# A decoder layer on eight cores: leaving out the repeated products of TensorE in the two norms of the tail

## The chip, the cores and the metric

The kernel runs as one program on all 8 cores of a Trainium2 chip. Each core has TensorE (PE, with its weight loads shown as PEld), VectorE (DVE), ScalarE (ACT), GpSimd (POOL) and SyncE (SP), which issues most of the DMAs. The metric is the device time in microseconds (us) of the slowest core; a smaller one is better.

## The reference, cut to what matters

One layer with 1024 tokens and a model width of 1024. The last three of its steps are the subject here: the mixer's output goes through layer norm 2, a SwiGLU block with a hidden width of 2816 and layer norm 3 follow, and a gated embedding is added at the end.

```python
h = _layer_norm(ALPHA * h + 0.5 * _swiglu(h, ffn1_w_in[i], ffn1_w_out[i]), ln1_g[i], ln1_b[i])
mix = _token_mix(h, positions, w_mix_in[i], lower_bounds[i], hgrn_norm_g[i],
                 w_proj_attn[i], w_proj_hgrn[i], w_mix_out[i])
h = _layer_norm(ALPHA * h + mix, ln2_g[i], ln2_b[i])
h = _layer_norm(ALPHA * h + 0.5 * _swiglu(h, ffn2_w_in[i], ffn2_w_out[i]), ln3_g[i], ln3_b[i])
h = h + jax.nn.sigmoid(h @ ple_w_gate[i]) * (p[i] @ ple_w_proj[i])
```

All of it is in 32-bit floats. The kernel makes a product of two such matrices from three matrix multiplications, of the high parts, and of each high part with the other's low part.

## The kernel before, in words

Each core owns 128 of the 1024 tokens. The tail (`tail_block`) works on these 128 rows alone, and streams the weights of the projections through a ring of units of 128 x 1024, each of 512 KB. SyncE loads a unit. ScalarE splits off its high part (L2345), VectorE its low part (L2351), and TensorE multiplies with it. `tail_schedule` gives the order of the units: the projections of the mixer ("hgrn", then "mix"), the embedding ("embed"), the SwiGLU block ("in" and "out", in steps), and the gate ("gate").

The tail has two norms, layer norm 2 (n = 0, after the "mix" units) and layer norm 3 (n = 1, after the last "out" units). In each the sums lie in two PSUM banks, one for each half of the 1024 columns. VectorE takes the statistics of each half (L2588) and joins them (L2590); ScalarE makes the deviation (L2503); VectorE its reciprocal (L2592) and the first two quarters of the normalized row, `xn` (L2594), ScalarE the other two (L2506). TensorE transposes `xn` in four pairs of 128 x 128 blocks (`turn_norm`, L2708), each pair after the quarter that it reads. ScalarE then makes the high part of the next product's stationary operand, `T_hi` (L2510), and VectorE the low part, `T_lo` (L2603, L2607). Between its share of `xn` and of `T_lo`, VectorE splits two units of weights in the first norm and one in the second (`meanwhile`).

At the head of `turn_norm` TensorE repeats one product, `T_hi[:, 0, :]` with `T_hi[:, four(0), :]`, `WARM_NORM[n]` times (L2721): 10 times in the first norm and 11 times in the second. The result goes to the bank `NORMED[n][0]`, is read by nobody, and is written over by the first transposes. The repeats have no wait and signal nothing. TensorE works through its instructions in order, so they stand between the last real product before the norm and the first transpose.

Behind the first norm TensorE does the six products of one "embed" unit, which need no normalized row, and then the "in" units, which wait for `T_hi` and, for their third product (L2679), for `T_lo`. Behind the second norm come the "gate" units at once. A further loop of repeated products, of zeros, at the start of the kernel (`WARM_START`, L1050) isn't touched.

## Time and profile before

| | |
|---|---|
| median of the runs | 1341.68 us |
| lowest run | 1340.33 us |
| profiled execution | 1340.59 us |
| span of its slowest core (core 6), first to last instruction | 1338.1 us |
| spans of the eight cores | 1337.1 to 1338.1 us |
| TensorE busy, slowest core | 1323.9 us |
| VectorE, ScalarE, GpSimd busy | 718.1, 580.2, 369.9 us |
| mean granted clock of TensorE, per core | 0.999 to 1.000 |

Times inside the profile count from the first instruction of the span. A granted clock of 1.00 is 2.4 GHz, one of 0.50 is 1.2 GHz; the mean over a stretch can lie between. A matmul's duration in the timeline runs to the modelled end of its pipeline, so the durations of neighbours overlap: how often a product can be issued is read from the distance of their starts. Idle time stands in brackets behind an instruction with the instruction that ended it.

### The profile page before, as it was taken

The page shows a single profiled execution, that of the slowest core. Times are in us where ns is not written, and L with a number is a line of the kernel's source. Part 1 is how long each engine was busy: PE and PEld are TensorE (multiplying, and loading weights), DVE is VectorE, ACT ScalarE, POOL GpSimd, SP SyncE. Part 2 cuts the span into 40 slices and gives each one's busy share as a digit, 9 for nine tenths or more (in the row PEclk, how much of TensorE's full clock was granted, in tenths as well). Part 3 has the DMA queues.
Part 4 walks back from the last instruction along what each step waited for, and adds up shares of the span by engine and source line. Part 5 has one row for each costly group of instructions (what it writes and reads, how often), then busy time and mean ns, then how long its engine had stood idle before and what let it go on. Part 6 is the DMA issues. An engine that isn't in the chain of part 4 may idle for free.

```text
span 1338.1 us, 17289 instructions; the slowest of 8 cores (1337.1 to 1338.1 us)
## 1 busy us (share of the span) xinstructions
PE 1323.9 (99%) x6607; PEld 1103.0 (82%) x6607; DVE 718.1 (54%) x952; ACT 580.2 (43%) x881; POOL 369.9 (28%) x277
## 2 busy tenths in 40 slices
PE   9999999999999999999999999999999999999997
PEld 7888888888888888888887988989888888877886
DVE  5945444544454255668675324324543443289986
ACT  5433333333334133367775323223532121377875
POOL 0665556555654004202005423222122100010000
PEclk9999999999999999999999999999999999999999
DMA  7232233223323897688965213113611113489993
GB/s 223 71 117 77 66 95 95 79 64 95 95 73 101 214 262 193 161 243 216 284 189 155 80 40 119 50 61 95 185 48 48 32 48 95 126 270 332 335 334 112
DMA packets 67056, 186.59 MB, mean 139 GB/s; under 512 B 8224, under 2 KB 18336, under 8 KB 66976
## 3 DMA queue, kind: packets, MB, share of 16 engines
q1 hardware_dynamic: 65536, 180.78, 45.2%
q10 hardware_dynamic: 1440, 4.72, 1.3%
q8 instruction: 53, 0.87, 0.3%
q14 instruction: 27, 0.22, 0.1%
HBM read 173.42 MB, written 12.06 MB: 139 GB/s over the span
## 4 chain that ended last, share of the span: by engine, by line
PE 93%; DVE 4%; ACT 1%; DMA 1%; issue 0%; POOL 0%; SPq 0%; ACTq 0%; DVEq 0%
PE bank L1285 23%; PE bank L161 19%; PE bank L162 19%; PE bank L163 19%; PE bank L2675 2%; PE bank L2679 2%; PE bank L2676 2%; DVE hT_lo L2351 1%; PE bank L2278 1%; PE bank L2265 1%; DVE w_lo L2351 1%; DMA w_raw<-in_units 1%; PE bank L2239 1%; PE bank L1688 1%; PE bank L253 1%; PE bank L1706 1%
## 5 line engine op out<-in xcount | busy, mean ns | idle before, releaser
L144 DVE TENSOR_TENSOR w_lo<-w_raw,w_hi 128x1024 fp32r<-128x1024 f32 x104 | 132.1, 1275 | 141.0 <-ACT w_hi L1223 118.0
L161 PE MATMUL bank<-w_hi,hT_hi 128*128 128x512 f32 x480 | 189.8, 395 | 0.0
L163 PE MATMUL bank<-w_hi,hT_lo 128*128 128x512 f32 x480 | 187.2, 390 | 0.0
L162 PE MATMUL bank<-w_lo,hT_hi 128*128 128x512 f32 x480 | 187.0, 390 | 0.0
L1285 PE MATMUL bank<-hT_hi,w_hi 128*128 128x512 f32 (+2 forms) x448 | 160.4, 358 | 0.0
L1285 PE MATMUL bank<-hT_lo,w_hi 128*128 128x512 f32 (+2 forms) x448 | 158.2, 353 | 0.0
L1285 PE MATMUL bank<-hT_hi,w_lo 128*128 128x512 f32 (+2 forms) x448 | 157.5, 352 | 0.0
L163 PEld LDWEIGHTS bank<-w_hi,hT_lo 128*128 128x128 f32 x480 | 90.1, 188 | 19.2
L161 PEld LDWEIGHTS bank<-w_hi,hT_hi 128*128 128x128 f32 x480 | 90.2, 188 | 18.0 <-DVE acc L969 0.2
L162 PEld LDWEIGHTS bank<-w_lo,hT_hi 128*128 128x128 f32 x480 | 90.2, 188 | 17.7
L1285 PEld LDWEIGHTS bank<-hT_hi,w_hi 128*128 128x128 f32 x448 | 84.5, 189 | 14.8 <-issue 4.6
L1285 PEld LDWEIGHTS bank<-hT_hi,w_lo 128*128 128x128 f32 x448 | 84.4, 188 | 10.0
L1285 PEld LDWEIGHTS bank<-hT_lo,w_hi 128*128 128x128 f32 x448 | 84.5, 189 | 9.2
L1223 ACT ACTIVATE w_hi<-w_raw 128x1024 fp32r<-128x1024 f32 x66 | 68.9, 1053 | 45.1 <-PE bank L163 28.6
L902 DVE TENSOR_TENSOR w_lo<-ffn_even_raw,w_hi 128x512 fp32r<-128x512 f32 x40 | 37.2, 935 | 86.3 <-POOL ffn_even_raw L851 57.9
L902 DVE TENSOR_TENSOR ffn_odd_lo<-ffn_odd_raw,ffn_odd_hi 128x512 fp32r<-128x512 f32 x40 | 34.9, 874 | 86.5 <-POOL ffn_odd_raw L851 57.9
L144 DVE TENSOR_TENSOR w_lo<-ffn_out_raw,w_hi 128x1024 fp32r<-128x1024 f32 x50 | 61.9, 1242 | 31.1 <-ACT w_hi L139 31.0
L741 ACT ACTIVATE hT_hi<-ffn_lo_raw 128x256 fp32r<-128x256 f32 (+1 forms) x66 | 31.8, 485 | 100.8 <-DMA ffn_lo_raw<-g_rows 100.8
L162 PE MATMUL bank<-hT_lo,ffn_odd_hi 128*128 128x512 f32 x184 | 71.7, 390 | 0.0
L161 PE MATMUL bank<-hT_hi,ffn_odd_hi 128*128 128x512 f32 x184 | 71.7, 390 | 0.0
L163 PE MATMUL bank<-hT_hi,ffn_odd_lo 128*128 128x512 f32 x184 | 71.6, 389 | 0.0
L161 PE MATMUL bank<-hT_hi,w_hi 128*128 128x512 f32 x180 | 70.3, 390 | 0.2 <-DVE w_lo L907 0.2
(371 smaller groups left out, 2930.3 us busy)
## 6 DMA issues: line engine op xcount, KB each, us to landing
w_raw<-in_units SPq DMA_DIRECT2D x164, 512.0 KB, 5.4
ffn_out_raw<-in_units SPq DMA_DIRECT2D x50, 512.0 KB, 5.8
acc<-in_units SPq DMA_DIRECT2D x36, 512.0 KB, 18.2
more_raw<-in_units SPq DMA_DIRECT2D x36, 512.0 KB, 18.7
g_rows<-ffn_tiles SPq DMA_DIRECT2D x44, 256.0 KB, 3.9
ffn_lo_raw<-g_rows SPq DMA_DIRECT2D x22, 256.0 KB, 6.3
ffn_lo_raw<-g_rows SPq DMA_DIRECT2D x44, 128.0 KB, 4.7
acc<-in_x ACTq DMA_DIRECT2D x8, 512.0 KB, 7.3
```

What stands on the lines that cost most here:

```text
L144: dve.tensor_tensor(self.lo[:, ring_slot(u), :], self.raw_place(u)[0], self.hi[:, ring_slot(u), :].bitcast(F32), ALU.subtract).then_inc(se ...
L161: pe.matmul(out, s_hi, m_hi, start=start and x == 0, stop=False, skip_group_check=onto)
L162: pe.matmul(out, s_hi, m_lo, start=False, stop=False, skip_group_check=onto)
L163: last = pe.matmul(out, s_lo, m_hi, start=False, stop=stop and x == n - 1, skip_group_check=onto)
L741: act.activation(g_hi[g_place(n)], g_raw[g_place(n)], ACT.Copy).then_inc(tok_high, 1)
L902: dve.tensor_tensor(form_lo, src, form_hi.bitcast(F32), ALU.subtract).then_inc(w_ready, 1)
L1223: act.activation(W.hi[:, ring_slot(unit), :], W.raw_place(unit)[0], ACT.Copy).then_inc(W.hi_ready, 1)
L1285: ins = pe.matmul(out, (s_hi, s_hi, s_lo)[x % 3], (m_hi, m_lo, m_hi)[x % 3], start=p.opens and x == 0, stop=p.closes and x == n - 1)
L2351: dve.tensor_tensor(lo, tail_raw(K, u), hi.bitcast(F32), ALU.subtract).then_inc(K.tail_lo_ready, 1)
L2675: pe.matmul(ps[bank][:, :], s_hi, w_hi[n][:, half(h)], start=start, stop=False)
L2676: pe.matmul(ps[bank][:, :], s_hi, w_lo[n][:, half(h)], start=False, stop=False)
L2679: return pe.matmul(ps[bank][:, :], s_lo, w_hi[n][:, half(h)], start=False, stop=stop)
```

## The change

`WARM_NORM` becomes (0, 0), so that both loops at the head of `turn_norm` run no time. The repeated products are left out in both norms; nothing else in the program differs, and nothing that is computed for the output depends on them.

```diff
--- before.py
+++ after.py
@@ -332,7 +332,7 @@
-WARM_START, WARM_NORM = 14, (10, 11)
+WARM_START, WARM_NORM = 14, (0, 0)
```

## Rows read from the trace of the kernel before

**Rows 1.** The page, busy times of the engines, then the granted clock in 40 slices
```profile
PE 1323.9 (99%) x6607; PEld 1103.0 (82%) x6607; DVE 718.1 (54%) x952; ACT 580.2 (43%) x881; POOL 369.9 (28%) x277
...
PEclk9999999999999999999999999999999999999999
```

**Rows 2.** Instructions of L2721: count, then shortest, median and longest duration in ns
```profile
L2721 PE MATMUL bank<-tail_T_hi x21: 388/389/398, 1212.0 to 1317.6; 128*128 128x512 f32 x21
```

**Rows 3.** Timeline of TensorE, core 6, first norm: start, us, line, operation, count
```profile
1212.03 2.44 PE L2721 MATMUL bank<-tail_T_hi 128*128 128x512 f32 x10
1214.33 1.56 PE L2708 MATMUL bank<-ident,tail_xn 128*128 128x128 f32 x8
1215.65 0.48 PE L2675 MATMUL bank<-w_hi,tail_pT_hi 128*128 128x512 f32 x1
...
1218.22 0.50 PE L2679 MATMUL bank<-w_hi,tail_T_lo 128*128 128x512 f32 x1 [0.47 <-DVE tail_T_lo L2607]
...
1222.75 0.47 PE L2675 MATMUL bank<-hT_hi,tail_T_hi 128*128 128x512 f32 x1 [0.59 <-DVE hT_lo L2351]
```

**Rows 4.** Timeline of VectorE, core 6, first norm
```profile
1212.23 0.70 DVE L2588 BATCH_NORM_STATS2 tail_stats<-bank 128x6 f32<-128x512 f32 x1 [0.36 <-PE bank L2679]
...
1213.73 0.55 DVE L2594 TENSOR_SCALAR tail_xn<-bank,tail_mean_var,tail_rstd 128x256 f32<-128x256 f32 x1
...
1221.39 3.49 DVE L2351 TENSOR_TENSOR hT_lo<-acc,hT_hi 128x1024 fp32r<-128x1024 f32 x3
```

**Rows 5.** Timeline of the weight loads, core 6, first transposes of each norm
```profile
1214.33 0.20 PEld L2708 LDWEIGHTS bank<-ident,tail_xn 128*128 128x128 f32 x2 [0.28 <-DVE tail_xn L2594]
...
1317.91 0.20 PEld L2708 LDWEIGHTS bank<-ident,tail_xn 128*128 128x128 f32 x2 [0.32 <-DVE tail_xn L2594]
```

**Rows 6.** Timeline of TensorE, core 6, second norm
```profile
1315.33 2.68 PE L2721 MATMUL bank<-tail_T_hi 128*128 128x512 f32 x11
1317.91 1.55 PE L2708 MATMUL bank<-ident,tail_xn 128*128 128x128 f32 x8
1319.72 0.50 PE L2675 MATMUL bank<-hT_hi,tail_T_hi 128*128 128x512 f32 x1 [0.26 <-ACT tail_T_hi L2510]
...
1320.95 0.50 PE L2679 MATMUL bank<-hT_hi,tail_T_lo 128*128 128x512 f32 x1 [0.50 <-DVE tail_T_lo L2607]
...
1325.48 0.47 PE L2675 MATMUL bank<-hT_hi,tail_T_hi 128*128 128x512 f32 x1 [0.58 <-DVE hT_lo L2351]
```

**Rows 7.** Timeline of TensorE at the end: the last product of core 2, of core 3
```profile
1332.18 0.40 PE L2679 MATMUL bank<-w_hi,tail_T_lo 128*128 128x512 f32 x1
...
1332.64 0.40 PE L2679 MATMUL bank<-w_hi,tail_T_lo 128*128 128x512 f32 x1
```

**Rows 8.** Stretches of core 2: length, busy us by engine, granted clock, DMA share, GB/s
```profile
1334.60:1334.70 0.10, 0.00 (x0) 0.00 (x0) 0.07 (x1) 0.00 (x0) 0.00 (x0) 0.76 0.96 369
1334.70:1337.00 2.30, 0.00 (x0) 0.00 (x0) 0.00 (x0) 0.00 (x0) 0.00 (x0) 0.50 0.40 151
```

**Rows 9.** A stretch of core 3 at the end, columns as in rows 8
```profile
1337.10:1337.20 0.10, 0.00 (x0) 0.00 (x0) 0.00 (x0) 0.00 (x0) 0.00 (x0) 0.58 0.00 0
```

**Rows 10.** Timeline of TensorE, core 1, at the kernel's start
```profile
9.48 0.50 PE L1072 MATMUL bank<-hT_hi,w_hi 128*128 128x512 f32 x1 [2.03 <-ACT hT_hi L691]
```

**Rows 11.** A stretch of core 1 at the start, columns as in rows 8
```profile
7.00:9.50 2.50, 0.47 (x2) 0.15 (x2) 0.04 (x1) 0.70 (x2) 0.00 (x0) 1.00 0.95 304
```

**Rows 12.** Timeline of TensorE, core 6: the last transposes and the next product
```profile
1329.69 1.04 PE L2790 MATMUL bank<-ident,tail_y 128*128 128x128 f32 x8
1330.48 0.48 PE L2675 MATMUL bank<-w_hi,tail_T_hi 128*128 128x512 f32 x1
```

**Rows 13.** Timeline of VectorE, core 6, second norm
```profile
1315.21 1.29 DVE L2588 BATCH_NORM_STATS2 tail_stats<-bank 128x6 f32<-128x512 f32 x2
...
1324.12 1.22 DVE L2351 TENSOR_TENSOR hT_lo<-w_raw,hT_hi 128x1024 fp32r<-128x1024 f32 x1
```

**Rows 14.** The stretch between the two norms, core 6, columns as in rows 8
```profile
1222.80:1315.30 92.50, 91.50 (x416) 74.58 (x417) 82.29 (x87) 70.35 (x85) 0.00 (x0) 1.00 0.98 328
```

## The prediction

> **What bounds the kernel now.** I read the page first, then the timelines of TensorE, VectorE and ScalarE around the two norms, then the granted clock by stretches. The page gives TensorE 1323.9 us of the span of 1338.1 us, with the clock at its upper level in every slice [rows 1]: the reader should see an engine that is hardly ever without work, so that whatever stops or slows its products shows in the end of the kernel, unless it next has to wait for something anyway. The 21 repeated products are one line, 388 to 398 ns each [rows 2]. Products are pipelined: ten of them cover 2.44 us, so one follows the other after (2.44 - 0.39) / 9 = 0.228 us [rows 3]; that spacing, not the 0.39 us, is the price of a product.
>
> In the first norm TensorE issues the first repeat at 1212.03 and the first transposes at 1214.33 [rows 3]. Ten repeats at 0.228 us end their issue at 1214.31. In the same time VectorE does the second half of the statistics from 1212.23, released by the last real product, and writes the first quarter of the normalized row from 1213.73 to 1214.28 [rows 4]. The row that matters is the weight load of the first transpose: it starts at 1214.33 after 0.28 us of idleness that VectorE's write ended [rows 5]. In the second norm it is the same picture: first repeat at 1315.33, eleven of them at (2.68 - 0.39) / 10 = 0.229 us until 1317.85, transposes at 1317.91 [rows 6], whose weight load had waited 0.32 us for VectorE [rows 5]. So the repeats lie wholly in the shadow of the statistics. What ends last there is VectorE, not TensorE.
>
> **The change, part by part.** *Removed:* 21 matmuls and their 21 weight loads, 10 x 0.228 + 11 x 0.229 = 4.8 us of TensorE's issue time. Nothing else goes: the repeats wait for nothing and signal nothing, their bank is written afresh by the transposes, and no DMA and no other queue is touched. What the path gains is the time by which a repeat outlasted VectorE's write: the issue ended 0.02 us and 0.06 us before the transposes started, so between nothing and those few hundredths. I take 0.
>
> *Turned into idle time:* TensorE now stands still from 1212.03 to 1214.33, 2.30 us, and from 1315.33 to 1317.91, 2.58 us. Behind each come eight transposes in pairs, with waits between them, then products. The question of this change is whether the clock survives that. The trace has two kinds of rows on it. For a fall: at the end of the kernel core 2 issues its last product at 1332.18, so would be free at 1332.41, and its clock falls inside the tenth of a microsecond from 1334.60, to 0.50 after it (1.2 GHz instead of 2.4) [rows 7, 8], 2.2 us after the product; core 3, whose last product starts at 1332.64, falls inside the tenth from 1337.10, 4.3 us after 1332.87 [rows 7, 9]. These two are the earliest and the latest of the eight cores. Against a fall: at the start core 1 stood idle for 2.03 us before the product at 9.48 and had two matmuls on record from 7.0 to 9.5, and the clock stayed at 1.00 [rows 10, 11]. The idle stretches of the change, 2.30 and 2.58 us, are longer than the second and in the lower part of the first. They are followed by sparse work, and there are eight cores of which the slowest counts, so I take it that at least one core falls at each norm. The Trainium skill, "TensorE: Matmul & The Clock Gate", section "HAM oscillation — how this bites in real kernels", speaks against this change: waits between bursts of products send the array back to half rate and each burst starts slow. No stretch of this trace before its end shows that happening; by that section the sum is a loss, as worked out next.
>
> *Price of a fall.* With half the clock a product's spacing goes at most from 0.228 to 0.456 us, an estimate from the two levels; so each microsecond of low clock in which TensorE has work costs up to 0.5 us. How long it stays low once products are back no row shows. Bounds: nothing, and as the nearest row the 4.3 us that core 3 took to change its level in the other direction. I take 3 us, nearer to the latter, because the row gives no case under 2.2.
>
> First norm: the fall comes 2.2 to 4.3 us after 1212.03, at 1214.2 to 1216.3, and ends by 1217.2 to 1219.3. If early, some 1.6 us of it lie in dense products (from 1215.65), 0.8 us lost. If late, 3.0 us, 1.5 us lost. Two waits lie right behind: 0.47 us at 1218.22 for T_lo and 0.59 us at 1222.75 for the low half of a weight [rows 3]. Both are set by VectorE, which works from 1221.39 through three splits of weights [rows 4] that wait for no product of this stretch. A late TensorE finds these operands ready, and 1.06 us of the loss is covered. Left: 0 to 0.4 us, I take 0.2. Without that cover it would be the full 0.8 to 1.5 us.
>
> Second norm: fall at 1317.5 to 1319.6, end by 1320.5 to 1322.6. Until 1320.95 TensorE waits for ScalarE and VectorE three times over (0.26 and 0.50 us in the rows, and between the pairs of transposes) [rows 6]. Slower transposes hurt little: eight of them take 1330.48 - 1329.69 = 0.79 us in a dense row [rows 12], 0.1 us each, and 0.2 us at half clock. An early fall therefore costs nothing. A late one has 1320.95 to 1322.6 in dense products, 0.8 us lost, of which the wait of 0.58 us at 1325.48 covers most; that wait is for VectorE's split from 1324.12 [rows 6, 13]. With 4.3 us instead of 3 it lasts to 1323.9, 1.5 - 0.58 = 0.9 us lost. After 1325.48 nothing covers anything: what is late there is late at the end. The slowest of eight cores is a late one, so I take 0.5 us.
>
> Sum: 0 + 0.2 + 0.5 = 0.7 us. The profiled execution took 1340.59 us (span 1338.1 us and 2.5 us around it), which lies between the lowest run, 1340.33 us, and the median, 1341.68 us. Forecast 1341.3 us.
>
> **The rivals.** *The clock doesn't fall.* Core 1's start speaks for it (2.03 us idle, 1.00); core 2's end speaks against it. Then the change costs nothing: 1340.6 us. This is also what the Trainium skill gives, "TensorE: Matmul & The Clock Gate", section "Why this matters for your kernels": the idle stretch it warns of is longer than either of these two. By that advice the sum is 0; core 2's fall 2.2 us after its last product doesn't agree with it.
>
> *It falls later and in dense work.* If the low stretch has its full 4.3 us among products at both norms, 2.15 us are lost twice, and only the last wait of each stretch (0.59 and 0.58 us) gives something back: 4.3 - 1.17 = 3.1 us, 1343.7 us. For it speaks that the products resume within 1.3 us of the first transpose in the first norm; against it, that the fall would have to come after them.
>
> *Slower by more than 2%.* The clock falls at the first norm and doesn't come back while the ring of weights feeds the products. The stage from 1222.8 to 1315.3 has 91.5 us of TensorE work in 92.5 us [rows 14], so at half clock it would lose up to 46 us, 1387 us. It decides from 27 / 0.5 = 54 us of low clock on. Against it: TensorE is dense there, and under dense work no slice of the page is low [rows 1].
>
> *Faster.* VectorE reads its statistics out of PSUM while the repeats write to another bank; with TensorE still it might read faster. The 512 columns took 0.70 us beside repeats in the first norm [rows 4] and two halves 1.29 us in the second [rows 13]. A tenth off some 2 us from the statistics to the first write, twice, would be 0.4 us: 1340.2 us. No row has this operation without products beside it.
>
> *The edit does nothing:* excluded, since the counts become zero and the line has all 21 products.
>
> **How the numbers follow.** Short fall, mostly covered (1341.3 us): 0.62. No fall (1340.6 us): 0.25. Fall in dense work (1343.7 us): 0.10. Slightly faster (1340.2 us): 0.02. Lasting fall (1387 us): 0.01. The undisturbed runs before lie 1.35 us apart, so the first four cases reach from 1340.2 - 1.35 to 1343.7 + 1.35 us; with a little for another day's runs I give 1338.5 to 1345.5 us. 2% is 27 us, about what a measurement of this kernel can tell from no change. Only the lasting fall is beyond it: slower 0.01, and as much for a gain that I can't name: faster 0.01, same 0.98.
>
> **What would show it.** In the profile after, L2721 is gone, TensorE has 6586 matmuls, and the waits list transposes behind tail_xn with some 2.2 and 2.5 us. The granted clock by stretches shows 0.50 for about 3 us within 1214 to 1220 and 1317 to 1324 on most cores, products there about 0.45 us apart, and the waits at 1218, 1222 and 1325 shortened or gone while the end moves by under 1 us. A clock of 1.00 in both stretches would leave the second case; a shift of 3 us or more would say that the cover is not there. I would be wrong altogether if low clock were seen beyond 1230.

## The result and the profile after

The median after is 1353.84 us over 20 runs (1341.28 to 1488.55), against 1340.78 us over 20 runs of the kernel before on the same chip. The ratio, by the means of 18 executions of each (1348.2 and 1340.9 us), is 1.0054, with a 95% interval of 1.0037 to 1.0071: slower by half a per cent. By the medians it would be 1.0097, because the median after stands in the upper of two groups. That is within the 2% that the prediction called the same, but the forecast was 1341.3 us within 1338.5 to 1345.5 us.

The median hides two groups. Nine executions after took 1341.28 to 1343.12 us (median 1341.65), ten took 1353.83 to 1355.46 us (median 1354.46). (One more after and two before were disturbed by over 100 us and are left out here.) The other 18 before lie within 1340.11 to 1342.22 us, and none is near 1354. So the question isn't why the kernel is 13 us slower, but what happens in half of its executions. The profiled one, of 1354.71 us, is of the upper group. The page of after, its first and its second part:

```profile
span 1352.4 us, 17247 instructions; the slowest of 8 cores (1338.0 to 1352.4 us)
...
PE 1337.5 (99%) x6586; PEld 1116.2 (83%) x6586; DVE 713.5 (53%) x952; ACT 581.2 (43%) x881; POOL 371.2 (27%) x277
...
PEclk9999999999999999999999999999999999998887
```

The 21 products are gone (6586 left), and yet TensorE is busy for longer than before [rows 1]. The granted clock is full until the last four slices and then 0.8 or 0.7 to the end. The spans and mean clocks of the cores of after say that it isn't everywhere:

```profile
core 0: 1339.1 us, clock 0.997
core 1: 1338.0 us, clock 0.998
core 2: 1351.3 us, clock 0.980
core 3: 1351.2 us, clock 0.980
core 4: 1352.4 us, clock 0.979
core 5: 1350.7 us, clock 0.982
core 6: 1351.3 us, clock 0.982
core 7: 1351.1 us, clock 0.981
```

Cores 0 and 1 took as long as before, the other three pairs 13 us more. In all ten executions of the upper group it is whole pairs (0 and 1, 2 and 3, 4 and 5, 6 and 7): 16 of the 76 pairs of the nineteen executions have spans of 1350.7 to 1353 us at a mean clock of 0.979 to 0.982, always both cores of a pair, and all others 1337 to 1341 us at 0.995 to 0.999.

TensorE's timeline on core 4 of after, the slowest: start, duration, engine, line, operation, and in brackets the idle time before it with its releaser.

```profile
1211.01 0.40 PE L2679 MATMUL bank<-w_hi,tail_T_lo 128*128 128x512 f32 x1
1213.55 1.64 PE L2708 MATMUL bank<-ident,tail_xn 128*128 128x128 f32 x8 [2.14 <-DVE tail_xn L2594]
...
1215.84 0.63 PE L2679 MATMUL bank<-w_hi,tail_pT_lo 128*128 128x512 f32 x1
1216.27 0.63 PE L2675 MATMUL bank<-w_hi,tail_pT_hi 128*128 128x512 f32 x1
...
1218.37 0.40 PE L2679 MATMUL bank<-w_hi,tail_T_lo 128*128 128x512 f32 x1
1218.60 0.39 PE L2675 MATMUL bank<-w_hi,tail_T_hi 128*128 128x512 f32 x1
...
1226.79 0.43 PE L2676 MATMUL bank<-w_lo,tail_T_hi 128*128 128x512 f32 x1
1227.05 0.43 PE L2679 MATMUL bank<-w_hi,tail_T_lo 128*128 128x512 f32 x1
...
1326.79 0.43 PE L2679 MATMUL bank<-w_hi,tail_gT_lo 128*128 128x512 f32 x1
1329.36 1.61 PE L2708 MATMUL bank<-ident,tail_xn 128*128 128x128 f32 x8 [2.14 <-DVE tail_xn L2594]
```

And its granted clock by stretches (length, then busy time and instructions of PE, PEld, DVE, ACT, POOL, then the clock, the DMA share and GB/s):

```profile
1211.20:1213.50 2.30, 0.20 (x1) 0.00 (x0) 1.63 (x6) 0.30 (x1) 0.00 (x0) 1.00 1.00 346
1215.20:1218.00 2.80, 2.80 (x8) 2.12 (x8) 2.77 (x6) 2.80 (x8) 0.00 (x0) 0.50 0.98 344
1218.60:1225.00 6.40, 6.40 (x29) 5.19 (x28) 6.33 (x10) 4.54 (x8) 0.00 (x0) 1.00 1.01 345
1226.00:1322.00 96.00, 96.00 (x385) 79.99 (x384) 77.31 (x79) 64.69 (x77) 0.00 (x0) 0.81 0.90 300
1331.40:1337.60 6.20, 6.20 (x14) 4.41 (x15) 6.06 (x14) 6.20 (x11) 0.00 (x0) 0.50 0.01 3
1338.20:1343.00 4.80, 4.80 (x20) 3.96 (x20) 3.13 (x3) 1.25 (x2) 0.00 (x0) 0.81 0.00 0
```

Read in order of time: TensorE idles as forecast; its clock falls to 0.50 for some 3 us and products come 0.43 us apart (1215.84 to 1216.27); at 1218.3 it is back at 1.00 and they come 0.23 us apart; and then, with no idle time in between, it drops to 0.81 near 1225.6. There a product comes every 0.26 us (1226.79 to 1227.05), until the end but for the second norm. In the kernel before, the same stage ran at 1.00 throughout [rows 14].

The bill of core 4, against core 4 before, whose last real products ahead of the two norms are these:

```profile
1211.79 0.39 PE L2679 MATMUL bank<-w_hi,tail_T_lo 128*128 128x512 f32 x1
...
1314.99 0.39 PE L2679 MATMUL bank<-w_hi,tail_gT_lo 128*128 128x512 f32 x1
```

From the last real product ahead of the first norm to the last one ahead of the second it is 115.78 us (1211.01 to 1326.79), against 103.20 us before (1211.79 to 1314.99): 12.6 us more. From there to the end it is 25.6 us (1352.4 - 1326.79) against 23.0 us (1338.0 - 1314.99): 2.6 us more. It reached the first norm 0.8 us earlier, so 12.6 + 2.6 - 0.8 = 14.4 us, the difference of the spans. On core 0 the first distance is 103.20 us after and 103.21 us before, and the second 22.9 to 23.0 us in both: nothing lost at all.

### The profile page after: what moved, and what is told of

It reads as the page before. It is cut to its first block, busy times and chain, and to the rows that moved or that the text cites. A ratio compares the mean times of both kernels' runs of the same rounds, so it can differ in the third digit from the quotient of the medians.

```text
span 1352.4 us, 17247 instructions; the slowest of 8 cores (1338.0 to 1352.4 us)
## 1 busy us (share of the span) xinstructions
PE 1337.5 (99%) x6586; PEld 1116.2 (83%) x6586; DVE 713.5 (53%) x952; ACT 581.2 (43%) x881; POOL 371.2 (27%) x277
## 4 chain that ended last, share of the span: by engine, by line
PE 96%; DVE 2%; DMA 1%; ACT 1%; POOL 0%; issue 0%; SPq 0%; DVEq 0%; ACTq 0%
PE bank L1285 23%; PE bank L161 19%; PE bank L163 18%; PE bank L162 18%; PE bank L2675 3%; PE bank L2679 3%; PE bank L2676 3%; PE bank L2278 1%; PE bank L2265 1%; DMA ffn_x<-in_xT 1%; PE bank L2239 1%; PE bank L1688 1%; PE bank L253 1%; PE bank L1706 0%; PE bank L1661 0%; PE bank L1682 0%
```

## The experiments

What had to be told apart: whether the level of 0.81 comes from the *idle gap* (or the clock's fall and return in it), from the *first* gap or the second, or from the *load* on TensorE's array in the tail, which a chip may or may not bear; and whether the repeats protect by what they multiply or just by being there. Where an expectation names a theory, it says by which of these it goes.

A difficulty ran through all of it: the chips that the runs met weren't alike. On the comparison's chip the kernel before took 1340.8 us; elsewhere it took 1366.7, 1429.6, 1418.3 and 1407.5 us, because some or all cores had stretches at 0.81 whatever the kernel. (Of the kernel before itself the times and mean clocks of the cores are on record there, 0.91 to 0.99, and no trace; the stretches are read from its variants.)

**One norm's repeats left out, half of them, or repeats of zeros.**

```diff
-WARM_START, WARM_NORM = 14, (10, 11)
+WARM_START, WARM_NORM = 14, (0, 11)    # n0_out
+WARM_START, WARM_NORM = 14, (10, 0)    # n1_out
+WARM_START, WARM_NORM = 14, (5, 11)    # n0_half
```

```diff
-                    pe.matmul(ps[NORMED[n][0]][:, :], T_hi[:, 0, :], T_hi[:, four(0), :], start=True, stop=True)
+                    pe.matmul(ps[NORMED[n][0]][:, :], zero[:, 0:P], zero[:, :], start=True, stop=True)
```

> The repeats are left out in the first norm alone (0 and 11). After the change, three pairs of cores of the profiled execution ran at a granted clock of 0.81 from 1223 to 1227 us on, some 5 to 9 us after the clock of at least one core of the pair had come back from 0.50 behind the first norm, and their spans were 13 us longer. Theory A: the return from the low clock behind the first norm sets this off. It expects all of the loss here: some executions with pairs of cores at 0.81 from about 1225 us on and 1352 to 1355 us, the others at 1341 to 1343 us. Theory B: the 0.81 has to do with the second norm or with the sum of both gaps; it expects no pair at 0.81 and 1340 to 1342 us. Theory C: 0.81 comes by chance, whatever the kernel; it expects it as often here as in the kernel before.

> The repeats are left out in the second norm alone (10 and 0). Theory A (the return from the low clock sets off 0.81): the clock falls to 0.50 at about 1318 us and comes back by 1322 us, 0.81 can come from about 1327 us on, and only 10 us of work are left, a fifth slower: 1340 to 1344 us in every execution, with no span above 1345 us. Theory B (the second norm carries the loss): executions at 1352 us or more as after the change. From the low clock itself both expect 0 to 1 us, as in the forecast.

> All 21 repeats stay, but multiply zeros with zeros, so TensorE issues as before and its array has nothing to switch. A memset on GpSimd is added, off the path. Theory A1: what sets off 0.81 is the clock going to 0.50 and back. If repeats of zeros hold the clock at 1.00, it expects no 0.81 and 1340 to 1342 us. Theory A2: it is the step from little to much work in the array, whatever the clock does. It expects pairs at 0.81 from about 1225 us on in some executions, and 1352 us or more there, though the clock never was at 0.50. If zeros don't hold the clock, this run is like the changed kernel, and tells nothing of the two.

> Five of the ten repeats stay in the first norm, eleven in the second: about 1.15 us of idle time in place of 2.3 us, at the end of the gap. Theory A1 (clock to 0.50 and back): such a gap is shorter than the 2.03 us of idle time at the start of the kernel before, over which the clock stayed at 1.00, so no fall, no 0.81, 1340 to 1342 us. Theory A2 (step of the work itself): TensorE still stops and starts again, so some executions with pairs at 0.81 and 1352 us or more, perhaps fewer than with no repeats.

Beside the kernel before at 1366.70 us: n0_out 1366.71 (ratio 0.9998, 0.9978 to 1.0017), n1_out 1366.99 (1.0000, 0.9979 to 1.0021), zeros 1366.58 (0.9992, 0.9971 to 1.0014), n0_half 1364.83 (0.9990, 0.9971 to 1.0009). No difference anywhere. The windows of core 0 in n0_out, then in zeros, then in n1_out show why (columns as above):

```profile
1219.00:1222.00 3.00, 2.91 (x11) 2.49 (x12) 3.00 (x6) 2.86 (x8) 0.00 (x0) 0.50 0.99 369
1252.00:1320.00 68.00, 68.00 (x267) 56.34 (x267) 57.54 (x58) 48.11 (x56) 0.00 (x0) 0.81 0.96 321
```

```profile
1252.00:1320.00 68.00, 68.00 (x267) 56.34 (x266) 57.79 (x58) 48.82 (x57) 0.00 (x0) 0.81 0.97 328
1333.00:1337.00 4.00, 3.66 (x18) 2.26 (x17) 3.37 (x9) 2.66 (x8) 0.00 (x0) 1.00 0.00 0
```

```profile
1252.00:1320.00 68.00, 68.00 (x267) 56.36 (x266) 57.54 (x58) 48.31 (x56) 0.00 (x0) 0.81 0.96 325
```

On this chip most of the stage between the norms runs at 0.81 with repeats of zeros ahead of it (zeros) and with the ten real ones (n1_out) too, 267 products in 68 us in all three. The idle gap isn't needed for that level, and where the level holds already, leaving out one norm's repeats costs nothing that can be measured. What the profiled executions do tell is the lower level: n0_out falls to 0.50 at the first norm on some cores (core 0: 1219 to 1222) and n1_out at the second, zeros at neither (core 0 is at 1.00 from 1333 to 1337), and n0_half not at the first. Five products, or ten of zeros, kept the clock from falling that far.

The same kernels were repeated on two more chips, to find one that is calm.

> The repeats are left out in the first norm alone (0 and 11), once more, since on the chip of the first four experiments the kernel before took 1366.7 us itself and its cores were at 0.81 for much of the tail whatever was done to the repeats. If the kernel before takes some 1341 us here, Theory A (the return from the low clock behind the first norm sets off 0.81) expects executions of two kinds, 1341 to 1343 us and 1352 to 1355 us, the second with pairs of cores at 0.81 from about 1225 us on; Theory B (the second norm, or both gaps together) expects 1340 to 1342 us only. If the kernel before takes 1360 us or more, both expect no difference.

> The 21 repeats on zeros once more, for the same reason. Where the kernel before takes some 1341 us: Theory A1 (the clock's own way to 0.50 and back sets off 0.81) expects 1340 to 1342 us and no 0.81, since zeros held the clock above 0.50 in both norms on the other chip; Theory A2 (the step of the array from little to much work does) expects executions at 1352 us or more with pairs at 0.81 from about 1225 us on.

> The 21 repeats on zeros, on one more chip: on the two before this one the kernel before has cores at 0.81 by itself (1366.7 and 1429.6 us), so nothing could be told there. Where the kernel before takes some 1341 us: Theory A1 (the clock's own way to 0.50 and back sets off 0.81) expects 1340 to 1342 us and no 0.81; Theory A2 (the step of the array from no work to much work does) expects some executions at 1352 us or more with pairs of cores at 0.81 from about 1225 us on, though the clock was not at 0.50. Where the kernel before takes 1360 us or more: no difference.

> Five of ten repeats in the first norm, on the same chip as the run on zeros. Where the kernel before takes some 1341 us: Theory A1 expects no fall of the clock at the first norm, no 0.81, 1340 to 1342 us; Theory A2 expects some executions at 1352 us or more. Where the kernel before takes 1360 us or more: no difference.

> No repeats in the first norm, eleven in the second, on the same chip. Where the kernel before takes some 1341 us: Theory A (the gap in the first norm is enough) expects about half of the executions at 1352 to 1355 us, with pairs of cores at 0.81 from about 1225 us on, and the others at 1341 to 1343 us; Theory B (both gaps are needed) expects 1340 to 1342 us in all. Where the kernel before takes 1360 us or more: no difference.

> The repeats left out in the first norm alone. Where the kernel before takes some 1341 us, with no core at 0.81: if the gap in the first norm is enough, some executions at 1352 to 1355 us with pairs of cores 13 us behind the others, the rest at 1341 to 1343 us; if the second norm is needed, 1340 to 1342 us in all. Where the kernel before takes 1350 us or more, with cores at 0.81 by itself, the tail of both kernels is at 0.81 and both theories expect no difference beyond 2 us.

> All 21 repeats, on zeros. Where the kernel before takes some 1341 us: if 0.81 follows the clock's return from 0.50, 1340 to 1342 us and no pair at 0.81, as the clock stays above 0.50 in the norms; if it follows the step from an idle array to a busy one, some executions at 1352 us or more. Where the kernel before is at 0.81 by itself: no difference beyond 2 us.

Inconclusive: one chip gave 1428.20, 1427.63, 1430.13, 1429.82 and 1431.62 us in this order beside 1429.6 us of the kernel before, the other 1418.40 and 1418.38 us beside 1418.25 us. Cores 4 to 7 had 0.81 in many short stretches long before the tail. Core 0 of n0_out_d shows that the level comes and goes without a gap, and doesn't even stay through one:

```profile
1193.00:1200.00 7.00, 6.83 (x31) 5.28 (x30) 6.38 (x9) 4.78 (x7) 0.18 (x1) 0.81 1.00 333
1216.00:1219.00 3.00, 3.00 (x12) 2.47 (x11) 3.00 (x5) 3.00 (x9) 0.00 (x0) 0.50 1.03 336
1221.00:1228.00 7.00, 6.89 (x31) 5.36 (x30) 6.93 (x11) 5.15 (x9) 0.00 (x0) 1.00 1.01 348
1246.00:1316.00 70.00, 70.00 (x275) 58.12 (x274) 59.58 (x60) 49.58 (x58) 0.00 (x0) 0.81 0.97 326
```

It is at 0.81 before the norm, 0.50 in it, at 1.00 for some time behind it, and at 0.81 again. With zeros at both norms the last of these stretches is the same (276 products in 70 us at 0.81).

**Falls on purpose, in an earlier stage.** Into the first SwiGLU block, with all repeats in place, go pauses (nine small products of zeros, each waiting for the one before it), half pauses (four) and ten products with zero weights; they add zeros to the sums.

```diff
+IN_SITES = {3: "pause", 5: "zeros", 7: "pause", 9: "half", 11: "pause", 13: "zeros", 15: "pause", 17: "half", 19: "pause"}
+OUT_SITES = {6: "zeros", 12: "pause", 18: "half", 30: "pause", 40: "zeros", 48: "pause"}
...
+    for _ in range(PAUSE[kind]):
+        tick.after(pe, pe.matmul(out[:, 0:P], zero[:, 0:P], zero[:, 0:P], start=fresh, stop=fresh, skip_group_check=True))
```

> The kernel before with its repeats, and sites put into two earlier, dense stretches of TensorE, each some 38 us from the next in the first (the first projection of the SwiGLU block, 40 to 430 us) and further apart in the second (its output, 450 to 700 us). A site is one of three: a pause (9 small products of zeros, each awaited before the next, so some 2.3 to 3 us with little in the array; 8 sites), half a pause (4 of them; 3 sites), or no pause but ten products with zero weights (4 sites). Theory A1 (the clock's fall to 0.50 and its return set off 0.81): on cores that are otherwise at 1.00 there, the clock falls at most pauses, and some pairs of cores go to 0.81 within 4 to 10 us of the return; never after half pauses and zero weights. Theory A2 (the step from little to much work, whatever the clock does): 0.81 after all three kinds. Theory D (0.81 needs the load of the tail itself, with DMA and VectorE near their limits): the clock falls at the pauses and comes back, and no pair goes to 0.81 behind them. The time itself: 8 pauses of up to 3 us with low clock behind them, 3 halves, 4 x 2.3 us of products: 40 to 70 us more than the kernel before.

It took 1437.51 us (one run of the kernel before beside it: 1411.41 us), with cores 4 to 7 at 0.81 time and again whatever stood there; so only cores 0 to 3 tell something. On these the pauses made 18 falls to 0.50, none at the half pauses or the zero weights. Core 0, a pause in the timeline and the windows behind it:

```profile
71.69 3.41 PE L1062 MATMUL bank<-ffn_zero 128*128 128x128 f32 x9
75.15 0.80 PE L161 MATMUL bank<-hT_hi,ffn_odd_hi 128*128 128x512 f32 x1
75.75 0.63 PE L162 MATMUL bank<-hT_lo,ffn_odd_hi 128*128 128x512 f32 x1
```

```profile
75.00:78.00 3.00, 2.94 (x8) 2.27 (x8) 0.00 (x0) 0.00 (x0) 2.86 (x3) 0.50 0.23 87
165.00:200.00 35.00, 34.87 (x153) 28.35 (x151) 16.56 (x20) 12.02 (x22) 14.44 (x11) 1.00 0.15 47
```

Every one of the 18 came back to 1.00, and none was followed by 0.81 before 720 us. A fall and a return alone don't bring the level, in this stage, where DMA moves 47 GB/s and not 330. In the tail of the same execution, with all 21 repeats of the kernel before in place, the same core is at 0.81 all the same:

```profile
1299.00:1368.00 69.00, 69.00 (x272) 57.15 (x271) 58.15 (x59) 48.11 (x56) 0.00 (x0) 0.81 0.97 323
```

**A lighter load in the tail, with and without the repeats.** In the tail's products (`part`) the third one (light1), or the second and the third (light2), take a stationary operand of zeros, so the low parts are left out of the sums; the number of products and all waits stay. The pair with `_out` has `WARM_NORM = (0, 0)` besides. The cut shows the third product; light2 changes the second in the same way.

```diff
-                return pe.matmul(ps[bank][:, :], s_lo, w_hi[n][:, half(h)], start=False, stop=stop)
+                return pe.matmul(ps[bank][:, :], K.zero[:, :] if LIGHT else s_lo, w_hi[n][:, half(h)], start=False, stop=stop)
```

> The kernel before with a lighter tail: in every product of the tail's projections the third matmul (low part of the rows by high part of the weights) takes a tile of zeros as its weights, so it runs as long but switches little; the low part of the rows is left out of the result. All repeats stay. On die 0 of the last chips the cores are at 1.00 until 1192 us and at 0.81 for most of the tail (spans of 1348 to 1350 us). If 0.81 follows the load of the array, die 0 is at 0.81 for less of the tail here, or not at all (spans of 1337 to 1343 us). If it doesn't, die 0 is as in the kernel before.

> The same lighter tail with the repeats left out in both norms. Theory A (the gap sets off 0.81 where the load alone doesn't): if light1 has die 0 at 1.00 behind the first norm, some pairs are at 0.81 here from some 5 to 10 us behind it on, and their spans are up to 13 us longer. Theory D (0.81 comes from the load alone, and the gap only moves it): the same share of the tail at 0.81 as in light1, spans within 2 us.

> A still lighter tail: zeros as the weights of the second and the third matmul of each product, the rest as in light1, all repeats kept. If 0.81 follows the load, die 0 should be at 1.00 for the whole tail: spans of 1337 to 1339 us.

> light2 with the repeats left out. Theory A: the step behind the gap is now from nothing to a third of the load, and 0.81 stays away or is rarer than in light1_out; what is left is the low clock at 0.50 behind each norm, 0 to 3 us on the spans of die 0. Theory D: no 0.81 at all, and likewise 0 to 3 us.

Cores 4 to 7 of this chip had 0.81 early in the run, so the medians (1397.27, 1397.39, 1397.90 and 1421.43 us; before 1407.50) say little, and cores 0 to 3 are compared. Before: spans of 1344.7 to 1346.5 us at a mean clock of 0.988 to 0.990 in ten of eleven executions. The slowest of the four cores took, in the median, 1339.3 us in light1 (7 of 8 executions), 1340.2 in light1_out (7 of 8), 1339.5 in light2 (11 of 11) and 1339.7 in light2_out (5 of 8). In the executions that aren't counted it took 1383 to 1494 us, and in that of the kernel before 1431 us. Core 2 of light1 and, below it, of light1_out:

```profile
1210.00:1317.00 107.00, 104.97 (x473) 84.09 (x472) 95.14 (x111) 80.19 (x103) 0.00 (x0) 1.00 0.98 327
```

```profile
1210.00:1215.00 5.00, 2.77 (x15) 1.71 (x14) 4.13 (x9) 1.47 (x4) 0.00 (x0) 1.00 0.99 338
1216.00:1219.00 3.00, 3.00 (x9) 2.31 (x7) 2.93 (x9) 3.00 (x7) 0.00 (x0) 0.50 1.04 352
1220.00:1317.00 97.00, 94.85 (x427) 76.16 (x425) 85.85 (x93) 73.48 (x90) 0.00 (x0) 1.00 0.96 320
```

The products, the DMA and the idle gap are as before; a third of the stationary operands is zeros, and the 0.81 is gone from the tail of these cores, with the repeats and without. Cores 4 to 7 show the same within one execution. Core 4 of light1 has 28 stretches of some 15 us at 0.81 up to 885 us, where its operands are full, and none after; its light tail begins near 1230 us:

```profile
440.20:455.00 14.80, 14.80 (x58) 12.32 (x57) 7.63 (x9) 5.32 (x9) 4.83 (x5) 0.81 0.11 32
1230.00:1371.00 141.00, 137.48 (x635) 109.91 (x634) 126.18 (x157) 108.36 (x145) 3.65 (x3) 1.00 0.98 323
```

At 0.81 DMA moves 32 GB/s there, at 1.00 it moves 323, so the level doesn't follow DMA. On this chip it follows what the array multiplies. And without it the change costs about the 0.7 us that had been forecast: +0.9 us (light1) and +0.2 us (light2).

The last pair takes away half as much: zeros in the third product of the second half of the columns alone.

```diff
+                return pe.matmul(ps[bank][:, :], K.zero[:, :] if LIGHT and h else s_lo, w_hi[n][:, half(h)], start=False, stop=stop)
```

> All repeats kept and a tail between that of the kernel before and light1: the third matmul takes zeros as its weights in one of two cases (the second half of the columns; in the in units, every second tile), a sixth of all matmuls of the tail's projections. light1 (a third) had no core of die 0 at 0.81, the kernel before on the same chip had die 0 there for most of the tail. The limit lies between; if it lies above this load, die 0 has spans of 1338 to 1340 us, else 1344 to 1350 us as in the kernel before.

> The same without the repeats. If light0 has die 0 at 1.00: Theory A (near the limit the gap behind the first norm sets 0.81 off) expects pairs of die 0 at 0.81 in some executions, with spans up to 13 us longer, as in the comparison; Theory D (the load alone decides) expects spans 0 to 2 us longer, from the low clock only. If light0 has die 0 at 0.81 too, both expect the same spans within 2 us, and the question stays open.

This chip was calm: before 1341.18 us. So it can't tell where the limit of the load lies. light0 took 1340.94 us (1.0001, 0.9991 to 1.0010), light0_out 1342.34 us (1.0017, 1.0000 to 1.0035). Ten of light0_out's eleven executions took 1341.07 to 1343.40 us (median 1342.23), one 1353.77 us, with cores 0 and 1 at 1351.2 and 1351.6 us and a clock of 0.980: the sign of after's upper group, on 1 of 44 pairs where after had 16 of 76. light0 has none in 40 (its eleventh execution, of 1375.50 us, has all of cores 4 to 7 low and isn't counted). That fits a load that is smaller by a sixth and still near what the chip grants, but one event doesn't prove it: in one of the 21 executions of the kernel before, with its repeats, cores 4 and 5 alone took 1359.8 and 1359.2 us at a clock of 0.978.

The profiled execution of light0_out also prices the low clock at the second norm. From the last real product ahead of it to the end, cores 0, 3, 6 and 7, which fall between 1317.0 and 1319.7 for about 3.4 us, take 23.0 to 23.1 us, as in light0 (23.0 to 23.3). Core 4 falls for as long but later, at 1320.4, with its products already dense, and takes 23.7 us:

```profile
1320.50:1323.80 3.30, 2.93 (x7) 2.11 (x7) 3.20 (x10) 3.30 (x8) 0.00 (x0) 0.50 0.00 0
```

Core 5 takes 24.4 us: its clock stays at 0.50 from 1319.8 to 1326.6, 6.8 us. Its windows:

```profile
1319.40:1325.80 6.40, 6.39 (x18) 4.22 (x17) 6.06 (x14) 6.40 (x13) 0.00 (x0) 0.53 0.00 0
1327.00:1330.00 3.00, 3.00 (x14) 2.43 (x13) 3.00 (x4) 1.71 (x3) 0.00 (x0) 1.00 0.03 5
```

That one core makes the span, 1340.3 us, where the others end at 1337.6 to 1339.1 us. Core 1 of light1_out is the same case: low from 1319.7 to 1326.5, 24.4 us to the end against 23.0 in light1, and the slowest of its four.

No run beat both kernels. Repeats of zeros took the time of the kernel before beside them, but only on chips that had 0.81 anyway.

## Why the prediction was right and wrong

**The repeats were hidden: right.** On core 4 the transposes wait 2.14 us for VectorE's `xn` at both norms, and core 0's distance from norm to norm is 103.20 us with the repeats gone and 103.21 with them. Removing 4.8 us of issue gained nothing.

**The clock falls at each norm: right, on most cores.** In the profiled execution six of eight fell at the first norm (not 5 and 6), at 1214.1 to 1215.9, and came back at 1217.5 to 1219.3; forecast were 1214.2 to 1216.3 and 1217.2 to 1219.3. At the second norm five fell.

**What a microsecond at half clock costs: nearly right.** The estimate was a spacing of up to 0.456 us; it is 0.427 us (core 4, ten products from 1333.00 to 1337.27).

**The first norm's cover: right.** 0.2 us were forecast; core 0 lost nothing and core 1 0.1 us (103.26 against 103.16), though both were at 0.50 for over 3 us. The waits that were to pay for it, at 1218.22 and 1222.75 [rows 3], are gone on core 0, which was at 1.00 for the rest of the stage: behind its first transposes the next idle time is at 1313.52, and that one, 0.93 us, stands in the kernel before too.

```profile
1215.49 2.06 PE L2708 MATMUL bank<-ident,tail_xn 128*128 128x128 f32 x8 [2.14 <-DVE tail_xn L2594]
...
1313.52 0.50 PE L2675 MATMUL bank<-w_hi,tail_gT_hi 128*128 128x512 f32 x1 [0.93 <-DVE tail_gT_lo L2653]
```

**The second norm: right mechanism, too small.** The term was 0.5 us, from 3 us at half clock and 4.3 at most. An early fall of 3.4 us costs about nothing, as forecast, and a late one 0.7 us (core 4 of light0_out), where the late case counted 0.8 us mostly covered. But a core that stays low for 6.8 us loses 1.4 us (24.4 against some 23.0), and the slowest core counts. Together the executions without 0.81 lost 1341.65 - 1340.6 = 1.05 us, where the sum was 0.7 us (and 1342.23 - 1340.88 = 1.35 us in the light0 pair).

**The price of a fall: this step failed.** It counted with two levels, and with a clock that is done once it is back at 1.00. There is a third level, 0.81, and in half of the executions pairs of cores went to it. In the profiled one that was 5.6 to 9.4 us after the return, where a core had fallen at all, and but for a fall to 0.50 at the second norm on five of them these cores stayed there to the end. The lasting fall was a rival, but at 0.50 for the whole stage (1387 us) and with a chance of 0.01; the argument against it was that under dense work no slice was low [rows 1]. That told of one execution with the repeats; after, the level stands just in the dense work. At 0.81 the stage would have been priced from the rows of after: core 4 issues 385 products in 96.0 us, 0.249 us each, and core 6 before 393 in 87.0 us (1226 to 1313), 0.221 us each, so 385 x 0.028 = 10.8 us in that stretch, and with the second norm and the end the 13 us between the groups. The prediction named low clock beyond 1230 as what would refute it; that is what came.

**What is shown and what isn't.** Shown: the 13 us are the 0.81 on pairs of cores; on the chip of the light runs the level follows the load of the array; on some chips it comes with all repeats in place, without a gap; on the comparison's chip it came in ten of nineteen executions without the repeats and in none of 18 with them. Not shown: which part of the gap sets it off there, or that the load of the array is the limit there too. A core needn't fall to 0.50 itself: 5 and 6 didn't and went to 0.81 with their partners; and cores 0 and 1 both fell, came back and were spared. A fall in an earlier stage didn't bring it. That a whole chip stops and starts its densest work together is an explanation that fits, but no run separates it from the clock's own return. Whether the first norm's repeats alone suffice, and whether repeats of zeros would, also stays open: the runs that leave out one norm's and those with zeros met no calm chip.

## What to carry to other kernels

Work that looks like idle filler on TensorE can be free in the schedule and still hold the clock: ask what the clock does in the gap, and also in the dense work behind it. Before a filler goes, look at several executions and at every core's clock, since a median can stand on either of two groups; and find out whether your chip is at 0.81 in that stage anyway, because there leaving out one norm's repeats measured as nothing. If low clock is a rival, price it at each level the chip can grant, as (products in the stage) x (spacing at that level less the spacing now).

## What the runs showed of the hardware

- The granted clock has a level of 0.81 beside 0.50 and 1.00. Products of 512 columns then come every 0.263 us (three from 1227.05 to 1227.84 on core 4), 0.427 us at 0.50 and 0.230 us at 1.00 (seven from 1218.37 to 1219.98). So 0.81 costs 0.263 / 0.230 = 14% of the spacing, less than the 1 / 0.81 = 23% of the clock.
- On the comparison's chip the level comes to pairs of cores, never to a single one, and to both pairs of a die in three of the ten executions only. The Trainium skill, "TensorE: Matmul & The Clock Gate", section "Seeing it yourself", tells of a current limit that takes a whole die to 13/16 of the clock once three of its cores run dense products, and that products of zeros don't trip it. The level agrees (0.81), and the light runs point the same way: with zeros in a third of the products the tail of cores 0 to 3 was at 1.00. But the kernel before ran eight dense cores at a mean clock of 0.999 to 1.000 (core 6 in [rows 14]), with spans of 1337.1 to 1338.1 us, and after had limited and unlimited pairs on one die; here the measurement decides.
- Chips differ, and one chip may differ with time: the kernel before took 1341 to 1430 us over the chips. On one chip its only execution beside the pauses took 1411.41 us, and 18 of 21 later ones 1340.2 to 1341.9 us.
- The stretches at 0.50 behind the norms and the pauses lasted about 3.4 us or about 6.8 us, and behind the idle waits of the norms (2.1 to 2.4 us) they didn't come on every core. Nine small products that wait for each other over 3.41 us were followed by 0.50 in 18 of 32 cases on cores 0 to 3, four in none, and with five full products in the gap of the first norm no core fell there.
